# An encoder block's last stage: VectorE sums the next weight tile ahead of the second low part of the current one

## The chip, the cores and the metric

One Trainium2 chip, one core of it. The metric is device time of one execution in microseconds. Two runs of the kernel before are at hand, and one of them was also profiled.

## The reference

An encoder block on x (1, 512, 2048) in float32: RMS norm, one input projection, two attention mixers (a sliding-window one with sinks, 16 heads of 64, and a latent one, 8 heads of 128 + 64), each gated by SiLU. The part that the change touches is the end:

```python
mixed = jnp.concatenate([out_a, out_b], axis=-1)     # (1, 512, 2048)
x = x + jnp.einsum('bsc,cd->bsd', mixed, w_out)      # w_out (2048, 2048)
return rms_norm(x, final_norm_w)
```

## The kernel before, in words

Each engine has its own program, with an order written out by hand, and waits on semaphores for the others. Numbers are float32; a product of two matrices is done as three matmuls (`three`, L1341 to L1345) over a high part of each operand (rounded to fp32r by ScalarE) and a low part (the value minus the high part, by VectorE or GpSimd): high x high, low x high, high x low. The activations have 16 tiles of 128 features by 512 tokens (`mixed`), which are the stationary operand in blocks of 128 x 128; a matmul streams 512 columns of a weight.

Columns 0 to 1023 of the output projection are computed straight from `w_stream`. Columns 1024 to 2047 are computed from `w_pairs` with fewer products, by sums of blocks of weights and of activations. `w_pairs` has 16 tiles of 1 MB, each of four blocks of 128 x 512; the kernel goes through them in `VISITS` = 16 visits, v = 0 to 15. What happens to tile v:

- SyncE starts its transfer to `t_raw[v % 2]`; there are two such buffers. For v from 2 on (L312 to L315) it waits until both low parts of visit v - 2 are done:

```python
sp.wait_ge(t_low[0], v - 1)
sp.wait_ge(t_low[1], v - 1)
sp.dma_start(t_raw[v % 2][:, :, :], w_pairs[v, :, :, :]).then_inc(t_landed[v % 2], 16)
```

- VectorE, `part_sums(v)`: waits for the landing (L1212), then takes blocks 0 and 1 minus (plus, from v = 8 on) blocks 2 and 3 in place, 128 x 1024 (L1213). From v = 8 on a second sum of 128 x 512 follows (L1216).
- ScalarE, `part_high(v, g)` (L691 to L708), for two groups: g = 0 is block 3 (v below 8) or blocks 2 and 3 (v from 8 on), g = 1 is blocks 0 and 1. For v below 8, g = 0 waits for the landing alone, g = 1 for the first sum; for v from 8 on both groups wait for sums, g = 0 for both of them. Each also waits until TensorE has used the buffer `t_hi[v % 2]` of visit v - 2 (`t_used`), or for `m_done` at v = 9.
- VectorE, `part_low(v, g)` (L1218 to L1221): waits for `part_high(v, g)`, and subtracts: 128 x 1024, but 128 x 512 for g = 0 below v = 8.
- TensorE: for v below 8, six matmuls when group 0 is low (L1341 and on, called from `m`), twelve when group 1 is. From v = 8 to 13, twelve (`m5`, `m1`) and twelve (`m6`, `m7`). Visits 14 and 15 are done together, 48 matmuls in all, in an order by which banks are finished; the first after `m1(14, 0)` needs `part_low(15, 0)`.

VectorE's program around this is a list of calls: `unit_sums`, `unit_low`, `pair_sums`, `pair_low` prepare sums of the activations, `residual` adds finished columns to y, then comes the loop over the visits. Between visit 8 and visit 9 stand eight sums of banks into y (`add`, L1234), which TensorE's visit 8 waits for in part. After visit 15 come the last sums, the norm's root and scaling, and the stores. GpSimd meanwhile multiplies finished parts of y by the final norm's gain (`gained`, L393), when ScalarE has squared them.

Of the kernel before, what the change touches and what calls it, by code (L numbers as in the profile page):

```python
# [100 lines left out]
def build(nc, w_stream, w_pairs, x_t, x_nat, gains, final_w, tables, out):  # L101
    with ExitStack() as ctx:
# [123 lines left out]
        u_at = [(r_rstd, r_rstd + 3 * KB), (r_rstd + 6 * KB, r_rstd + 9 * KB), (r_kr, r_kr + 3 * KB)]  # L226
        u_at += [(r_mixed + 6 * KB * n, r_mixed + 6 * KB * n + 3 * KB) for n in range(4)] + [(r_mixed + 24 * KB, r_kr + 6 * KB)]
        u_hi = [at(f"u_hi{j}", [P, 3, 256], F32R, o) for j, (o, _) in enumerate(u_at)]
        u_lo = [at(f"u_lo{j}", [P, 3, 256], F32R, o) for j, (_, o) in enumerate(u_at)]
        fw = [at(f"fw{n}", [P, SEQ], F32, o) for n, o in enumerate((r_ckv + 6 * KB, r_mixed + 28 * KB, r_mixed + 30 * KB, r4 + 32 * KB))]  # L230

# [12 lines left out]
        def part_slots(v, g):  # L244
            return slice(0, 2) if g == 1 else slice(3, 4) if v < 8 else slice(2, 4)

        def dead(mx):

            pair = mx[:, :, :].rearrange("p k c -> p (k c)")[:, P:P + 768].rearrange("p (a b c) -> p a b c", a=2, b=3)
            return pair[:, :, 0:3:2, :]  # L250
# [529 lines left out]
        def _(dve):  # L780
# [412 lines left out]
            def pair_sums(j):  # L1193

                if j < 7:
                    dve.wait_ge(w_used, WO0 + 9 + j)
                else:
                    dve.wait_ge(o_done, 8)
                if j >= 2:
                    dve.wait_ge(p_low, j - 1)  # L1200
                even, odd = by_tile(mixed, 2 * j), by_tile(mixed, 2 * j + 1)
                dve.tensor_tensor(p_sum[:, j % 2, 0, :, :], even[:, :, 1, :], even[:, :, 0, :], ALU.subtract).then_inc(p_summed, 1)
                dve.tensor_tensor(p_sum[:, j % 2, 1, :, :], odd[:, :, 0, :], odd[:, :, 1, :], ALU.subtract).then_inc(p_summed, 1)  # L1203

            def pair_low(j):
                dve.wait_ge(p_high, j + 1)
                dve.tensor_tensor(dead(mx_lo[j]), p_sum[:, j % 2, :, :, :], dead(mx_hi[j]).bitcast(F32), ALU.subtract).then_inc(p_low, 1)

            def part_sums(v):

                raw = t_raw[v % 2]
                dve.wait_ge(t_landed[v % 2], 16 * (v // 2) + 16)  # L1212
                dve.tensor_tensor(raw[:, 0:2, :], raw[:, 0:2, :], raw[:, 2:4, :], ALU.subtract if v < 8 else ALU.add).then_inc(t_summed, 1)  # L1213
                if v >= 8:
                    dve.wait_ge(t_summed, 2 * v - 7)
                    dve.tensor_tensor(raw[:, 2, :], raw[:, 2, :], raw[:, 3, :], ALU.add).then_inc(t_summed, 1)  # L1216

            def part_low(v, g):  # L1218
                dve.wait_ge(t_high, 2 * v + g + 1)
                s = part_slots(v, g)  # L1220
                dve.tensor_tensor(t_lo[v % 2][:, s, :], t_raw[v % 2][:, s, :], t_hi[v % 2][:, s, :].bitcast(F32), ALU.subtract).then_inc(t_low[g], 1)  # L1221
# [52 lines left out]
            for t in range(TOK):  # L1274
                residual(1, t)
            pair_sums(7)
            part_sums(2)
            part_low(1, 0)
            pair_low(7)
            part_low(1, 1)  # L1280
            for v in range(2, 9):
                part_low(v, 0)
                part_low(v, 1)
                part_sums(v + 1)

            dve.wait_ge(y_landed, 32)
            for q in range(2):
# [8 lines left out]
            part_sums(10)  # L1296
            for v in range(10, VISITS):
                part_low(v, 0)
                part_low(v, 1)
                if v < VISITS - 1:  # L1300
                    part_sums(v + 1)

            def scaled(n, t, last, gained):
                dve.wait_ge(o_root, n + 1)
                dve.reciprocal(fin[:, t, 2:3], fin[:, t, 1:2]).then_inc(o_recip, 1)
                dve.wait_ge(o_recip, n + 1)
                ys = y[:, t, SEQ * last:SEQ * last + SEQ]
                dve.scalar_tensor_tensor(out=ys, in0=ys, scalar=fin[:, t, 2:3], op0=ALU.mult, in1=fw[last][:, :], op1=ALU.mult)
                dve.wait_ge(o_gained, gained)
                ys = y[:, t, SEQ * (5 - last):SEQ * (5 - last) + SEQ]  # L1310
                dve.tensor_scalar(ys, ys, fin[:, t, 2:3], None, ALU.mult).then_inc(o_scaled, 1)
# [550 lines left out]
```

## Time and profile before

| | us |
|---|---|
| median of two runs | 689.8 (689.49 and 690.11) |
| the profiled execution | 690.11 |
| its span, from first to last instruction | 688.3 |

Times within the profile are microseconds from the span's start. PE is TensorE's matmuls, PEld its weight loads, DVE VectorE, ACT ScalarE, POOL GpSimd, SP SyncE. A name with a q behind it (SPq) is that engine's sequencer, where a transfer is issued. In the timelines a row is: start, duration, engine, line, operation, what it writes and reads with its shapes, how many instructions the row merges, and in brackets how long the engine was idle before it and what ended that.

### The profile page before, as it was taken

To read this page: it belongs to the slowest core of one execution; us is meant where nothing else is said; L and a number is where in the kernel's file an instruction comes from. 1 tells how busy PE (TensorE), PEld (TensorE's weight loads), DVE (VectorE), ACT (ScalarE), POOL (GpSimd) and SP (SyncE) were. 2 spreads that over 40 slices of the span, in tenths; PEclk is the share of its full clock that TensorE was granted. 3 is DMA by queue.
4 is the path that set the end of the run, shared out by engine and by line. 5 is a ranking of instruction groups with operands and counts; after the bars stand their busy time and mean duration, and the time that the engine had idled before them with its cause. 6 is when DMAs were issued, how large, how long until landed. Compare 5 with 4: busy or idle time off the path is not lost.

```text
span 688.3 us, 8810 instructions
## 1 busy us (share of the span) xinstructions
PE 659.9 (96%) x3126; PEld 550.3 (80%) x3126; DVE 444.2 (65%) x720; ACT 331.8 (48%) x622; POOL 274.0 (40%) x132
## 2 busy tenths in 40 slices
PE   9999999999999999999999999999999999798973
PEld 8888888888888888888888889888888887576752
DVE  6858041978864544654545668776528599669765
ACT  6832132313144554664745477678644334433335
POOL 0044442544163344244353257667775630401101
PEclk9999999999999999999999999999999999999988
DMA  8732222332131321222123121220237224663415
GB/s 292 266 123 92 92 92 91 96 118 92 62 122 63 122 92 62 92 92 93 62 91 119 65 93 62 93 69 25 91 101 282 92 93 161 230 252 138 180 62 245
DMA packets 22169, 81.96 MB, mean 119 GB/s; under 512 B 2417, under 2 KB 2673, under 8 KB 20081
## 3 DMA queue, kind: packets, MB, share of 16 engines
q1 hardware_dynamic: 18000, 73.41, 30.8%
q10 hardware_dynamic: 4128, 8.02, 3.4%
q8 instruction: 25, 0.41, 0.2%
q14 instruction: 16, 0.12, 0.1%
HBM read 77.22 MB, written 4.19 MB: 118 GB/s over the span
## 4 chain that ended last, share of the span: by engine, by line
PE 80%; DVE 12%; DMA 3%; ACT 2%; issue 2%; DVEq 0%; SPq 0%; ACTq 0%
PE bank L1341 23%; PE bank L1344 23%; PE bank L1345 23%; DVE t_lo L1221 4%; DMA t_raw<-w_pairs 3%; DVE t_raw L1213 2%; PE bank L1606 1%; ACT t_hi L708 1%; DVE y L1234 1%; DVE u_sum L1187 1%; DVE p_sum L1203 1%; PE bank L1485 1%; PE bank L1495 1%; DVE t_raw L1216 1%; PE bank L1371 1%
## 5 line engine op out<-in xcount | busy, mean ns | idle before, releaser
L328 POOL TENSOR_TENSOR w_lo<-w_raw,w_hi 128x1024 fp32r<-128x1024 f32 x84 | 205.4, 2450 | 271.5 <-ACT w_hi L421 271.3
L1341 PE MATMUL bank<-x_hi,w_hi 128*128 128x512 f32 x496 | 193.7, 391 | 0.0
L1344 PE MATMUL bank<-x_hi,w_lo 128*128 128x512 f32 x496 | 193.3, 390 | 0.0
L1345 PE MATMUL bank<-x_lo,w_hi 128*128 128x512 f32 x496 | 193.2, 390 | 0.0
L421 ACT ACTIVATE w_hi<-w_raw 128x1024 fp32r<-128x1024 f32 x93 | 98.1, 1055 | 130.4 <-PE bank L1341 110.7
L1345 PEld LDWEIGHTS bank<-x_lo,w_hi 128*128 128x128 f32 x496 | 93.1, 188 | 19.7
L1341 PEld LDWEIGHTS bank<-x_hi,w_hi 128*128 128x128 f32 x496 | 93.2, 188 | 18.7 <-DVE mixed L1039 0.2
L1344 PEld LDWEIGHTS bank<-x_hi,w_lo 128*128 128x128 f32 x496 | 93.2, 188 | 18.1
L393 POOL TENSOR_TENSOR y<-y,fw 128x512 f32<-128x512 f32 x12 | 20.0, 1687 | 105.5 <-ACT junk L681 78.1
L708 ACT ACTIVATE t_hi<-t_raw 128x1024 fp32r<-128x1024 f32 (+1 forms) x32 | 29.4, 946 | 49.6 <-DVE t_raw L1216 31.8
L1341 PE MATMUL bank<-w_hi,mx_hi 128*128 128x512 f32 x128 | 50.3, 393 | 0.0
L1345 PE MATMUL bank<-w_lo,mx_hi 128*128 128x512 f32 x128 | 49.9, 390 | 0.0
L1344 PE MATMUL bank<-w_hi,mx_lo 128*128 128x512 f32 x128 | 49.9, 390 | 0.0
L1221 DVE TENSOR_TENSOR t_lo<-t_raw,t_hi 128x1024 fp32r<-128x1024 f32 (+1 forms) x32 | 37.3, 1188 | 14.3 <-ACT t_hi L708 14.3
L519 ACT ACTIVATE bank<-pa,st_a 128x128 f32<-128x128 f32 x64 | 22.8, 357 | 43.0 <-DVE st_a L953 43.0
L1341 PE MATMUL bank<-t_hi,u_hi 128*128 128x512 f32 x48 | 20.4, 425 | 14.0 <-DVE t_lo L1221 11.5
L968 DVE TENSOR_TENSOR pta_lo<-bank,pta_hi 128x512 fp32r<-128x512 f32 x16 | 11.1, 691 | 32.1 <-ACT pta_hi L526 32.0
L1345 PEld LDWEIGHTS bank<-w_lo,mx_hi 128*128 128x128 f32 x128 | 24.0, 188 | 5.0
L856 DVE TENSOR_TENSOR t<-bank,sin_r 32x512 f32<-32x512 f32 x40 | 27.5, 687 | 0.5
L1341 PEld LDWEIGHTS bank<-w_hi,mx_hi 128*128 128x128 f32 x128 | 24.0, 188 | 4.7
L1344 PEld LDWEIGHTS bank<-w_hi,mx_lo 128*128 128x128 f32 x128 | 24.1, 188 | 4.7
L1341 PE MATMUL bank<-t_hi,mx_hi 128*128 128x512 f32 x64 | 26.1, 407 | 1.6 <-DVE t_lo L1221 1.4
(239 smaller groups left out, 1227.4 us busy)
## 6 DMA issues: line engine op xcount, KB each, us to landing
w_raw<-w_stream SPq DMA_DIRECT2D x93, 512.0 KB, 3.3
t_raw<-w_pairs SPq DMA_DIRECT2D x15, 1024.0 KB, 4.8
y<-x_nat ACTq DMA_DIRECT2D x4, 1024.0 KB, 6.1
out<-y SPq DMA_DIRECT2D x8, 512.0 KB, 3.1
xs<-x_t SPq DMA_DIRECT2D x4, 512.0 KB, 5.6
mixed<-x_t SPq DMA_DIRECT2D x4, 512.0 KB, 5.9
t_raw<-w_pairs ACTq DMA_DIRECT2D x1, 1024.0 KB, 7.6
fw<-final_w ACTq DMA_DIRECT2D x4, 256.0 KB, 4.7
```

The source lines that it names most:

```text
L328: pool.tensor_tensor(w_lo[:, s % HL, :], w_raw[:, s % RAW, :], w_hi[:, s % HL, :].bitcast(F32), ALU.subtract)\
L393: pool.tensor_tensor(y[:, t, cols], y[:, t, cols], fw[n][:, :], ALU.mult).then_inc(o_gained, 1)
L421: act.activation(w_hi[:, s % HL, :], w_raw[:, s % RAW, :], ACT.Copy).then_inc(w_hi_ready, 1)
L519: act.activation(B[4][:, P * k:P * k + P], pa[:, slot, k, :], ACT.Exp, bias=st[:, 1, k:k + 1], scale=A_SCALE, accum_out=st[:, 3, k:k + 1])
L708: act.activation(t_hi[v % 2][:, s, :], t_raw[v % 2][:, s, :], ACT.Copy).then_inc(t_high, 1)
L856: ins = dve.tensor_tensor(t2[32 * q:32 * q + 32, :], src[32 * o:32 * o + 32, :], sin[32 * q:32 * q + 32, :], ALU.mult)
L968: dve.tensor_tensor(pta_lo[:, :], B[6][:, :], pta_hi[:, :].bitcast(F32), ALU.subtract).then_inc(a_pt_lo, 1)
L1213: dve.tensor_tensor(raw[:, 0:2, :], raw[:, 0:2, :], raw[:, 2:4, :], ALU.subtract if v < 8 else ALU.add).then_inc(t_summed, 1)
L1221: dve.tensor_tensor(t_lo[v % 2][:, s, :], t_raw[v % 2][:, s, :], t_hi[v % 2][:, s, :].bitcast(F32), ALU.subtract).then_inc(t_low[g], 1)
L1341: ins = pe.matmul(dst, ah, bh, start=start, stop=False, skip_group_check=goes_on)
L1344: pe.matmul(dst, al, bh, start=False, stop=False, skip_group_check=goes_on)
L1345: return pe.matmul(dst, ah, bl, start=False, stop=stop, skip_group_check=goes_on)
```

## The change

In the vector engine's program `part_sums(v + 1)` is put between the two low parts of visit v, for v = 2 to 8 and v = 10 to 14; `part_sums(2)` is put behind `pair_low(7)`. Visit 9 stays as it was. No other engine's program is changed.

```diff
@@ -1274,14 +1274,14 @@
             for t in range(TOK):
                 residual(1, t)
             pair_sums(7)
-            part_sums(2)
             part_low(1, 0)
             pair_low(7)
+            part_sums(2)
             part_low(1, 1)
             for v in range(2, 9):
                 part_low(v, 0)
+                part_sums(v + 1)
                 part_low(v, 1)
-                part_sums(v + 1)
 
             dve.wait_ge(y_landed, 32)
             for q in range(2):
@@ -1296,9 +1296,9 @@
             part_sums(10)
             for v in range(10, VISITS):
                 part_low(v, 0)
-                part_low(v, 1)
                 if v < VISITS - 1:
                     part_sums(v + 1)
+                part_low(v, 1)
```

## Rows read from the trace of the kernel before

**Rows 1.** The page, busy time by engine: us (share of the span) x instructions

```profile
PE 659.9 (96%) x3126; PEld 550.3 (80%) x3126; DVE 444.2 (65%) x720; ACT 331.8 (48%) x622; POOL 274.0 (40%) x132
```

**Rows 2.** Waits from 565 to 690 us: total, times, longest

```profile
DVE t_lo L1221 <- ACT t_hi L708: 14.3, 13, 4.0
PE bank L1341 <- DVE t_lo L1221: 12.9, 8, 5.0
...
DVE t_raw L1213 <- DMA t_raw<-w_pairs: 4.6, 4, 1.6
```

**Rows 3.** Windows: busy us (instructions) by engine, then granted clock, DMA share, GB/s

```profile
627.20:658.40 31.20, 30.31 (x134) 24.78 (x133) 25.40 (x24) 11.38 (x14) 4.12 (x2) 1.00 0.49 168
664.20:668.20 4.00, 3.97 (x9) 3.10 (x10) 2.39 (x3) 0.00 (x0) 0.00 (x0) 0.50 0.00 0
```

**Rows 4.** Timeline of VectorE, a visit from 8 on, and visit 15's lows

```profile
642.91 1.22 DVE L1213 TENSOR_TENSOR t_raw<-t_raw 128x1024 f32<-128x1024 f32 x1
644.17 0.69 DVE L1216 TENSOR_TENSOR t_raw<-t_raw 128x512 f32<-128x512 f32 x1
645.98 2.36 DVE L1221 TENSOR_TENSOR t_lo<-t_raw,t_hi 128x1024 fp32r<-128x1024 f32 x2 [1.13 <-ACT t_hi L708]
648.26 1.22 DVE L1213 TENSOR_TENSOR t_raw<-t_raw 128x1024 f32<-128x1024 f32 x1
...
662.95 2.36 DVE L1221 TENSOR_TENSOR t_lo<-t_raw,t_hi 128x1024 fp32r<-128x1024 f32 x2 [1.12 <-ACT t_hi L708]
```

**Rows 5.** Timeline of TensorE, three matmuls that had waited

```profile
624.44 0.80 PE L1341 MATMUL bank<-t_hi,u_hi 128*128 128x512 f32 x1 [2.53 <-DVE y L1234]
...
641.92 0.50 PE L1341 MATMUL bank<-t_hi,u_hi 128*128 128x512 f32 x1 [0.89 <-DVE t_lo L1221]
...
664.23 0.79 PE L1341 MATMUL bank<-t_hi,u_hi 128*128 128x512 f32 x1 [5.01 <-DVE t_lo L1221]
```

**Rows 6.** The tile `t_raw`, 560 to 690 us: its 15 transfers from SyncE

```profile
DMA to landing us min/median/max: 4.6/4.8/8.0
```

**Rows 7.** The chain that ended last, in order of time, two transfers

```profile
607.60 4.67 DMA t_raw<-w_pairs
...
653.76 6.08 DMA t_raw<-w_pairs
```

**Rows 8.** Timeline of VectorE, a visit below 8

```profile
612.29 1.23 DVE L1213 TENSOR_TENSOR t_raw<-t_raw 128x1024 f32<-128x1024 f32 x1 [1.28 <-DMA t_raw<-w_pairs]
613.43 0.69 DVE L1221 TENSOR_TENSOR t_lo<-t_raw,t_hi 128x512 fp32r<-128x512 f32 x1
614.65 1.23 DVE L1221 TENSOR_TENSOR t_lo<-t_raw,t_hi 128x1024 fp32r<-128x1024 f32 x1 [0.53 <-ACT t_hi L708]
```

**Rows 9.** Timeline of VectorE, the instructions where the walk is anchored

```profile
584.26 1.21 DVE L1221 TENSOR_TENSOR t_lo<-t_raw,t_hi 128x1024 fp32r<-128x1024 f32 x1
...
590.45 2.28 DVE L1221 TENSOR_TENSOR t_lo<-t_raw,t_hi 128x1024 fp32r<-128x1024 f32 x1 [0.25 <-ACT t_hi L708]
593.60 1.35 DVE L1213 TENSOR_TENSOR t_raw<-t_raw 128x1024 f32<-128x1024 f32 x1 [0.87 <-DMA t_raw<-w_pairs]
...
623.11 4.86 DVE L1234 TENSOR_TENSOR y<-y,bank 128x512 f32<-128x512 f32 x8
...
635.51 2.31 DVE L1213 TENSOR_TENSOR t_raw<-t_raw 128x1024 f32<-128x1024 f32 x1
637.85 1.66 DVE L1216 TENSOR_TENSOR t_raw<-t_raw 128x512 f32<-128x512 f32 x1
```

**Rows 10.** Timeline of SyncE, the issues of transfers 4 and 11

```profile
592.80 0.33 SPq L315 DMA_DIRECT2D t_raw<-w_pairs  x1
...
630.32 0.33 SPq L315 DMA_DIRECT2D t_raw<-w_pairs  x1
```

**Rows 11.** Timeline of GpSimd from 575 us

```profile
590.35 7.45 POOL L393 TENSOR_TENSOR y<-y,fw 128x512 f32<-128x512 f32 x4 [27.33 <-DMA fw<-final_w]
634.84 4.12 POOL L393 TENSOR_TENSOR y<-y,fw 128x512 f32<-128x512 f32 x2 [37.04 <-ACT junk L681]
```

## The prediction

> **What bounds the kernel now.** I read the page's first lines, then the waits of the last 125 us, then the vector engine's timeline of that stretch, then the chain that ended last. The page says that TensorE is busy for 96% of the span [rows 1]; that share averages over stages, and the edit touches only the last one, the sixteen visits of the weight pairs (from about 578 us to 664 us, with the sums into y and the stores behind them). There TensorE does wait: 12.9 us before matmuls for `t_lo` of the vector engine [rows 2]. The vector engine in turn waited 14.3 us for ScalarE's `t_hi` and only 4.6 us for transfers [rows 2]. So in this stage DVE, ACT and the transfers turn round at nearly the pace of TensorE.
>
> The matmul pitch, from 134 records in 30.31 busy us, is about 0.227 us [rows 3]. A visit below 8 has 18 matmuls, 4.1 us; one from 8 on has 24, 5.45 us. The vector engine's visit from 8 on reads: sums at 642.91 and 644.17, a wait of 1.13 us for ScalarE, two lows at 645.98, the next sums at 648.26 [rows 4]. That is 5.35 us, as good as TensorE's 5.45. What ends last is the last low of group 0: `part_low(15, 0)` starts at 662.95, takes half of 2.36 us, ends at about 664.18, and the matmul that waited 5.01 us starts at 664.23 [rows 4, 5]. Everything behind it (48 matmuls less the three of m1(14, 0), the sums, the stores) is fixed work of about 24 us. So I ask when `part_low(15, 0)` ends after the change.
>
> **What the change moves.** No instruction is added or removed; on DVE `part_sums(v + 1)` goes ahead of `part_low(v, 1)`. Two things hang on that. The wish: ACT can start `part_high(v + 1, ...)` while DVE still has a low to do, which would cover the 1.13 us. The price: `part_sums(v + 1)` begins with a wait for the landing of transfer v + 1, and DVE runs in order, so `part_low(v, 1)` now stands behind that landing. The sync engine issues transfer v + 2 only when both lows of v are done (L313 to L315, one buffer of two each). Hence transfer v + 2 can't start before transfer v + 1 has landed and been summed. Before, transfer v + 2 left while v + 1 was in flight or landed, and had a whole visit to land. After, there is a closed ring for each visit: landing, sums, `part_low(v, 1)`, issue, landing.
>
> Its terms. The landing takes 4.6 to 8.0 us from issue, median 4.8 [rows 6]; two that the chain shows took 4.67 and 6.08 us [rows 7]. I take 4.8; the bounds stay 4.67 and, as the mean over the ring, 5.1 (eleven transfers of which three take 6.08 us would have about that mean). The sums of a visit below 8 hold DVE from 612.29 to 613.43, 1.14 us; the low of 1024 elements that follows takes 1.23 us [rows 8]. Semaphore hops: 0.02 from landing to sums, and 0.07 from a low's end to the issue (a low of 590.45 + 2.28 = 592.73 us, the issue at 592.80) [rows 9, 10]. Ring below 8: 4.80 + 0.02 + 1.14 + 1.23 + 0.07 = **7.26 us**. From 8 on both sums stand in it: 642.91 to 644.17 is 1.26, and 0.61 for the second (its 0.69 less the overlap of about 0.08 that back-to-back instructions show), so 4.80 + 0.02 + 1.87 + 1.20 + 0.07 = **7.96 us** [rows 4]. Both are above TensorE's 4.1 and 5.45, above the old DVE visit, and ACT's work fits inside: `part_high` of group 0 and 1 is over before the next landing. So the 1.13 us wait vanishes and a longer one for the transfer takes its place.
>
> The first edit (`part_sums(2)` behind `pair_low(7)`): the same four instructions stand ahead of `part_low(1, 1)`, which ended at 584.26 + 1.21 = 585.47 us and then released transfer 3 [rows 9]. I cost it at plus 0.1, with bounds of minus 0.6 and plus 0.7 (one 512-element low either way); `part_low(1, 0)` gets about a microsecond earlier, but group 1 of the visit follows `part_low(1, 1)` as before, so nothing is gained.
>
> The walk, with L(n) for the landing of transfer n:
> L(3) = 593.6 as before (`part_sums(3)` starts there after a wait for it) [rows 9], plus 0.1. `part_sums(3)` 1.28 (its 1.35 less overlap), then `part_low(2, 1)`. GpSimd multiplies y by the final gain from 590.35 for 7.45 us, to 597.8 [rows 11]; this low met it before and took 2.28 us instead of 1.2 [rows 9]; it still meets it. I take 2.28; without it 1.14 is saved. End 597.2, issue 597.3, where it was 592.80 [rows 10]: **+4.5 us**.
> L(4) = 602.1; four rings of 7.26: L(8) = 631.1; one of 7.96: L(9) = 639.1. Then `part_sums(9)` and `part_low(8, 1)`, 0.02 + 1.87 + 1.14, and the eight sums into y begin at 642.1; they began at 623.11 [rows 9]: **+19.0 us**.
> The eight sums, both lows of visit 9 and `part_sums(10)` are in the old order and transfer 10 is long in: unchanged. So transfer 11, issued at 630.32 before [rows 10], leaves at 649.3; L(11) = 654.1. GpSimd's other pair of gains (4.12 us at 634.84) [rows 11] made `part_sums(11)` take 2.31 and 1.66 us, 2.07 us over its usual sum [rows 9]. They hang on the sums into y and ACT's squares, move by the same 19 us, and still meet `part_sums(11)` (gains about 653.8 to 657.9); between nothing and 2.07 I take 2.07. L(12) = 654.1 + 7.96 + 2.07 = 664.2; three rings: L(15) = 688.0.
> From L(15) to the end of `part_low(15, 0)`: 0.02, sums 1.95, ACT's `part_high(15, 0)` 1.07 with hops, low 1.2, in all 4.33 with its hops, so 692.4 us, against 664.18: **+28.2 us**. In parts: +4.5 at the start, 14.5 for the rings up to 9, 9.2 from there.
>
> The profiled execution took 690.11 us (span 688.3), 0.3 above the median of 689.8. 690.1 + 28.2 = **718.3 us**, 4.1% more.
>
> **Does TensorE stay hidden?** At full clock it does 5.45 us in rings of 7.96 and so idles 2.5 us in each. Half clock is in this trace: after an idle stretch of 2.53 us a matmul at 624.44 begins a run of 6 at that rate, after 5.01 us a run of 9, with the granted clock at 0.50 (1.2 GHz) over the latter stretch [rows 3, 5]; pitch there 0.43 us, a loss of 0.2 each. Nine at half clock cost 1.8 us, and 5.45 + 1.8 = 7.3 is still below 7.96 (below 8: 4.1 + 1.8 = 5.9 of 7.26). So I cost the clock at nothing, with plus or minus 1.8 at the last start. The Trainium skill ("TensorE: Matmul & The Clock Gate", section "HAM oscillation — how this bites in real kernels") speaks against calling this free: where each tile's matmuls are shorter than the wait for the next tile's transfer, it describes the clock as falling in every tile, and the lost clock as added to the time. By that rule the loss would come on top, as priced in the first rival; this trace shows two such falls and a return after each.
>
> **Rivals.**
> *The clock falls and doesn't come back.* TensorE then has 24 x 0.427 = 10.25 us in a ring of 7.96 and becomes the bound; that begins at 2.5 / 0.2 = 12 or more matmuls at half clock in a visit. Visit 8 would end near 651.2 us, visits 9 to 13 take 51.2, the last 48 matmuls 20.5: 722.9 instead of 676.6 us, so **736 us**. For: idle in every ring of the size that began the first fall. Against: 6 and 9 of them in a row are what the trace shows, and work waiting at half clock closes the idle gap by itself.
> *Not slower: the transfers don't close the ring.* If a transfer were in by the time its sums come up, the 1.13 us would go, TensorE would run its visits at 5.45, and its stalls of 0.89 and 5.01 us [rows 5] and the 1.8 us of half clock behind the latter would go: 690.1 - 7.7 = **682.4 us**, 1.1% less. It decides where a transfer takes less than 5.45 - 3.16 = 2.3 us from issue to landing (below visit 8: 4.1 - 2.46 = 1.6). The shortest is 4.6 [rows 6]. For it only the idea that some other wait already lets transfer v + 2 go; the code has none.
> *The ring closes only from visit 10 on*, because slack ahead of it absorbs the first ones: +9.2 us, **699 us**. But at L(4) DVE already waits for transfers, and there is no second buffer to build slack in.
>
> **How the numbers follow.** Forecast 0.87; the clock 0.07; no ring 0.03; ring from 10 only 0.03. What a measurement of this kernel can tell from no change is about 2%, 13.8 us. The forecast's own range: eleven landings at 4.67 take off 1.4, no meeting with GpSimd 3.2, the start 0.6: 713; landings of 5.1 add 3.3, the clock at the end 1.8, the start 0.6: 724. Toward the clock case I widen to 727, and 712 below. Slower by over 2% (above 703.6) in the first two cases, 0.95 with a little for the mixed ones; within 2% 0.04; faster 0.01.
>
> **What would show it.** Right: SyncE's issues of transfers 4 to 9 stand 7.3 us apart and those of 12 to 15 8 us apart, each 0.07 us behind a low that directly follows sums; DVE's waits for ACT's `t_hi` shrink and its waits for the transfer grow from 4.6 us to some 25 to 35; ACT's and TensorE's busy time stay; TensorE idles 2 to 3 us a visit; the eight sums begin near 642 and `part_low(15, 0)` ends near 692. Wrong: if transfers still overlap a low of the visit before, if TensorE runs without gaps at half clock, or if landings with one transfer in flight are not near 4.8 us.

## The result, and the profile after

The changed kernel takes 718.24 us (the median of two executions, 717.88 and 718.60), against 689.8: ratio 1.0408, interval 1.0383 to 1.0433. The profiled execution is a third one. It took 716.37 us with a span of 714.6, so it lies 1.9 us under the median; readings of the trace are compared with the profiled 690.11 of before, a difference of 26.3 us. Of the two executions of e8 below, one was disturbed (950.4 us with a mean granted clock of 0.66) and is left out.

The waits from 565 us to the end, in us total, times and longest, against [rows 2]:

```profile
DVE t_raw L1213 <- DMA t_raw<-w_pairs: 43.8, 12, 4.4
...
PE bank L1341 <- DVE t_lo L1221: 31.4, 14, 5.4
...
DVE t_lo L1221 <- ACT t_hi L708: 4.0, 2, 2.9
```

VectorE waited 14.3 us for ScalarE and waits 4.0 now: the wish of the change (less waiting for ScalarE) is met. It waited 4.6 us for transfers and waits 43.8, and TensorE's wait for `t_lo` went from 12.9 to 31.4. The chain in order of time shows the ring, one visit after the other:

```profile
610.43 4.94 DMA t_raw<-w_pairs
615.37 0.02 issue
615.39 1.22 DVE t_raw L1213
616.62 1.15 DVE t_lo L1221
617.77 0.02 issue
617.78 0.02 SPq L314
617.80 0.03 issue
617.83 4.85 DMA t_raw<-w_pairs
```

From issue to issue is 7.40 us: landing, sums, the low of group 1, and the sync engine goes on at once. A line that begins with DMA is a transfer, from its issue to its landing. The chain of the kernel before held four transfers of this stage, two of them in [rows 7]; this one holds twelve. VectorE's timeline at the places where the walk of the prediction was anchored (start, duration, instruction, merged count, idle before), against [rows 8, 9] and [rows 4]:

```profile
593.55 2.90 DVE L1221 TENSOR_TENSOR t_lo<-t_raw,t_hi 128x1024 fp32r<-128x1024 f32 x2
...
615.39 1.22 DVE L1213 TENSOR_TENSOR t_raw<-t_raw 128x1024 f32<-128x1024 f32 x1 [4.43 <-DMA t_raw<-w_pairs]
616.54 1.82 DVE L1221 TENSOR_TENSOR t_lo<-t_raw,t_hi 128x1024 fp32r<-128x1024 f32 x2
...
640.79 4.87 DVE L1234 TENSOR_TENSOR y<-y,bank 128x512 f32<-128x512 f32 x8
...
652.80 2.09 DVE L1213 TENSOR_TENSOR t_raw<-t_raw 128x1024 f32<-128x1024 f32 x1 [0.66 <-DMA t_raw<-w_pairs]
...
662.53 1.23 DVE L1213 TENSOR_TENSOR t_raw<-t_raw 128x1024 f32<-128x1024 f32 x1 [3.60 <-DMA t_raw<-w_pairs]
...
670.35 1.23 DVE L1213 TENSOR_TENSOR t_raw<-t_raw 128x1024 f32<-128x1024 f32 x1 [3.52 <-DMA t_raw<-w_pairs]
```

The row at 616.54 is `part_low(v, 1)` and `part_low(v + 1, 0)` back to back: neither waits for ScalarE. The idle time now stands ahead of the sums, with the transfer as its releaser. The eight sums into y begin at 640.79 instead of 623.11, and the sums from visit 12 on are 7.8 to 8.0 us apart. The matmul that waits for `part_low(15, 0)`, against [rows 5]:

```profile
690.56 0.79 PE L1341 MATMUL bank<-t_hi,u_hi 128*128 128x512 f32 x1 [5.43 <-DVE t_lo L1221]
```

664.23 before, 690.56 now: 26.3 us, all of the difference of the two profiles. Behind it the time is the same within 0.1 us. The chain reaches this matmul by way of two lows in a row, `part_low(14, 1)` and `part_low(15, 0)`:

```profile
686.21 1.24 DVE t_raw L1213
687.47 0.69 DVE t_raw L1216
688.16 2.36 DVE t_lo L1221 x2
```

### The profile page after: what moved, and what is told of

It is laid out like the page before. It is cut to its first block, busy times and chain, and to the rows that moved or that the text cites. A ratio compares the mean times of both kernels' runs of the same rounds, so it can differ in the third digit from the quotient of the medians.

```text
span 714.6 us, 8810 instructions
## 1 busy us (share of the span) xinstructions
PE 665.7 (93%) x3126; PEld 553.4 (77%) x3126; DVE 443.8 (62%) x720; ACT 332.0 (46%) x622; POOL 272.6 (38%) x132
## 4 chain that ended last, share of the span: by engine, by line
PE 77%; DVE 11%; DMA 8%; issue 1%; ACT 1%; DVEq 0%; SPq 0%; ACTq 0%
PE bank L1341 23%; PE bank L1344 22%; PE bank L1345 22%; DMA t_raw<-w_pairs 8%; DVE t_lo L1221 3%; DVE t_raw L1213 3%; PE bank L1606 1%; DVE y L1234 1%; DVE u_sum L1187 1%; DVE p_sum L1203 1%; PE bank L1485 1%; PE bank L1495 1%; DVE t_raw L1216 1%; PE bank L1592 1%; PE bank L1593 1%
## 5 line engine op out<-in xcount | busy, mean ns | idle before, releaser
L393 POOL TENSOR_TENSOR y<-y,fw 128x512 f32<-128x512 f32 x12 | 18.0, 1519 | 134.2 <-ACT junk L681 108.0
L1341 PE MATMUL bank<-t_hi,mx_hi 128*128 128x512 f32 x64 | 28.8, 450 | 24.9 <-DVE t_lo L1221 24.9
L1213 DVE TENSOR_TENSOR t_raw<-t_raw 128x1024 f32<-128x1024 f32 x16 | 20.4, 1278 | 43.8 <-DMA t_raw<-w_pairs 43.8
L1341 PEld LDWEIGHTS bank<-t_hi,mx_hi 128*128 128x128 f32 x64 | 13.3, 208 | 32.3 <-DVE t_lo L1221 29.7
L1221 DVE TENSOR_TENSOR t_lo<-t_raw,t_hi 128x1024 fp32r<-128x1024 f32 (+1 forms) x32 | 35.2, 1120 | 4.0 <-ACT t_hi L708 4.0
```

The lines of the kernel that those rows point to most:

```text
L393: pool.tensor_tensor(y[:, t, cols], y[:, t, cols], fw[n][:, :], ALU.mult).then_inc(o_gained, 1)
L1341: ins = pe.matmul(dst, ah, bh, start=start, stop=False, skip_group_check=goes_on)
```

## The experiments

Theory A is the closed ring. B is that TensorE's clock or work makes up part of the loss. C is that the order of VectorE's instructions costs by itself, whatever the transfers do.

**e1, the first loop alone.**

```diff
             pair_sums(7)
-            part_sums(2)
             part_low(1, 0)
             pair_low(7)
+            part_sums(2)
             part_low(1, 1)
             for v in range(2, 9):
                 part_low(v, 0)
+                part_sums(v + 1)
                 part_low(v, 1)
-                part_sums(v + 1)
```

> Only the part of the change up to visit 8 (the early edit and the loop v = 2 to 8); visits 10 to 15 in the old order. Theory A (each visit closes a ring: landing, sums, low of group 1, issue, landing): the eight sums into y begin near 641 us as in the changed kernel (640.8) against 623.1, and from there the old pace holds, so +17.7 us: 707.5, between 705 and 710. DVE waits for transfers before sums some 4.3 us a visit up to visit 9 and under 2 after it. Theory B (the later half clock and TensorE's idle stretches make the loss): the loss up to visit 9 would be smaller than 14, since TensorE ran mostly at full clock there.

708.63 us, ratio 1.0268 (1.0251 to 1.0285), 18.9 us above the runs of before beside it (689.69). In its profile the eight sums begin at 641.93, 18.8 us later than before, and the last low of group 0 begins at 682.12, 19.2 us later, so nearly the whole loss is made ahead of the eight sums. Behind them part sums come 5.35 us apart again (661.76, 667.11, 672.46).

**e2, the second loop alone.**

```diff
             for v in range(10, VISITS):
                 part_low(v, 0)
-                part_low(v, 1)
                 if v < VISITS - 1:
                     part_sums(v + 1)
+                part_low(v, 1)
```

> Only the part for visits 10 to 14. Theory A: the eight sums begin at 623.1 as before, then 8.6 us are lost (26.3 of the profiled pair less 17.7): 698.5, between 697 and 701; the two parts add up to the whole within 2 us. Issues of transfers 13, 14, 15 stand 7.9 us apart. A rival by which only the sum of both closes anything (a late start that pushes the second part into other traffic) has this run within 3 us of before.

698.79 us, ratio 1.0143 (1.0119 to 1.0167), 9.1 us above before. 18.9 + 9.1 = 28.0, and the whole change costs 28.4: the parts add up. VectorE's timeline of e2:

```profile
644.22 1.22 DVE L1213 TENSOR_TENSOR t_raw<-t_raw 128x1024 f32<-128x1024 f32 x1 [3.58 <-DMA t_raw<-w_pairs]
652.21 1.23 DVE L1213 TENSOR_TENSOR t_raw<-t_raw 128x1024 f32<-128x1024 f32 x1 [3.69 <-DMA t_raw<-w_pairs]
660.06 1.23 DVE L1213 TENSOR_TENSOR t_raw<-t_raw 128x1024 f32<-128x1024 f32 x1 [3.55 <-DMA t_raw<-w_pairs]
667.93 1.23 DVE L1213 TENSOR_TENSOR t_raw<-t_raw 128x1024 f32<-128x1024 f32 x1 [3.57 <-DMA t_raw<-w_pairs]
```

Rings of 7.99, 7.85 and 7.87 us, where 7.96 was worked out.

**e8 and e11, the ring closed in another way: the old VectorE order, and SyncE waits for the sums.**

```diff
             for v in range(2, VISITS):
                 sp.wait_ge(t_low[0], v - 1)
                 sp.wait_ge(t_low[1], v - 1)
+                if v > 3:
+                    sp.wait_ge(t_summed, v if v < 9 else 2 * v - 8)
                 sp.dma_start(t_raw[v % 2][:, :, :], w_pairs[v, :, :, :]).then_inc(t_landed[v % 2], 16)
```

> The kernel before with the old VectorE order; only SyncE waits, from transfer 4 on, also until the sums of visit v - 1 are done before it issues transfer v. Theory A: the ring is closed without the low in it, 4.80 + 0.02 + 1.22 + 0.07 = 6.1 us below visit 8 and 6.85 from 8 on, against 4.2 and 5.35: about +10 us to the eight sums and +7 after them, so 703 to 710. Theory C: the instruction order on VectorE is what costs, so within 3 us of 690.

> The same kernel as e8, since one of its two runs was disturbed (its granted clock was 0.66): with the rings of 6.1 and 6.85 us that e8's profile shows, 704 to 707. If it is near 690, e8's profiled run was the odd one.

e8 took 705.48 us, e11 705.47 (ratio 1.0232, 1.0214 to 1.0250). No instruction of VectorE was moved, and 16.3 us are lost. e11's chain in order of time:

```profile
607.93 4.78 DMA t_raw<-w_pairs
612.74 1.24 DVE t_raw L1215
613.99 0.03 SPq L316
614.04 4.83 DMA t_raw<-w_pairs
618.90 1.24 DVE t_raw L1215
```

612.74 to 618.90 is 6.16 us, for 6.1 expected: the ring without the low in it. So the cost is in what a transfer waits for. Against C, this is the strongest run.

**e5, the transfers halved.** Only blocks 0 and 1 are transferred; blocks 2 and 3 keep what the first two tiles left there.

```diff
-                sp.dma_start(t_raw[v % 2][:, :, :], w_pairs[v, :, :, :]).then_inc(t_landed[v % 2], 16)
+                sp.dma_start(t_raw[v % 2][:, 0:2, :], w_pairs[v, :, 0:2, :]).then_inc(t_landed[v % 2], 16)
```

> The changed kernel, with transfers 2 to 15 cut to blocks 0 and 1 (512 KB instead of 1 MB); blocks 2 and 3 keep what the first two tiles left there, so that part of the projection is computed from other numbers. Theory A: a 512 KB transfer lands in about 3.3 us (the weight stream's median), so each of the eleven rings shrinks by 1.5 us: 718 - 16.5 = 701.5, between 698 and 705. Theory C (order alone): the transfer's length does not matter as long as it is hidden, within 3 us of 718.

705.11 us, 13.1 below the changed kernel and just outside the 698 to 705 expected. The chain shows why it is not 16.5:

```profile
596.04 3.66 DMA t_raw<-w_pairs
602.16 3.50 DMA t_raw<-w_pairs
608.12 3.52 DMA t_raw<-w_pairs
614.10 3.67 DMA t_raw<-w_pairs
620.22 3.93 DMA t_raw<-w_pairs
```

A half transfer lands in 3.5 to 3.9 us (median 3.7), not in the 3.3 of the weight stream that I took. The five rows have a mean of 3.66, so each of ten rings is 1.14 shorter. The eleventh transfer, the one with the wait of 0.66 us, can give back only these 0.66, and transfer 3 landed after 6.46 us instead of 7.10. The sum is 718.2 - 11.4 - 0.7 - 0.6 = 705.5. The loss follows the landing time, as A has it; what was off is my figure for the half transfer.

**e6, half transfers with the ring open.** As e5, but blocks 0 and 1 have three places and blocks 2 and 3 one.

```diff
+        t_back = t_raw[0][:, 2:4, :]
+        t_front = [t_raw[0][:, 0:2, :], t_raw[1][:, 0:2, :], t_raw[1][:, 2:4, :]]
...
+            for v in range(3, VISITS):
+                sp.wait_ge(t_low[0], v - 2)
+                sp.wait_ge(t_low[1], v - 2)
+                sp.dma_start(t_front[v % 3], w_pairs[v, :, 0:2, :]).then_inc(t_landed[v % 3], 16)
```

> The changed order and half transfers as in e5, with three places for blocks 0 and 1 and one for blocks 2 and 3 in the same 16 KB, so transfer v + 3 waits for the lows of v. Part of the projection is computed from other numbers, as in e5. Theory A: the ring is open, the time falls below e5 by what is left of the ring above TensorE's pace: 683 to 692. Theory C: no lower than e5 (701).

677.90 us, ratio 0.9828 (0.9790 to 0.9866). The same VectorE order as in e5 and, but for transfer 1, which is halved too, the same bytes; one place more for blocks 0 and 1, and 27.2 us less. VectorE's waits for transfers before sums are down to 0.4 us. It lies 5 us below the range, and the share of each cause in that is open. e6 has less to transfer than the kernel before, so its distance to that kernel is not a gain of the order.

**e7, fewer matmuls in ten visits,** v = 2 to 6 and 9 to 13; `lows` is false in these.

```diff
                 ins = pe.matmul(dst, ah, bh, start=start, stop=False, skip_group_check=goes_on)
                 if frees_chunk:
                     ins.then_inc(w_used, int(frees_chunk))
+                if not lows:
+                    return ins
                 pe.matmul(dst, al, bh, start=False, stop=False, skip_group_check=goes_on)
```

> The changed kernel with the product low x high left out in visits 2 to 6 and 9 to 13, a third of the matmuls of these. Theory A: TensorE is hidden in the ring, so nothing moves before the last low of group 0: 717 to 719.5, and it may even lose a us if the clock is lower at the end. Theory B (half clock or TensorE's own work is part of the loss): 6 or 8 matmuls less in ten visits are 1.4 to 1.8 us each at full clock, so 700 to 706.

The kernel as built goes further than its expectation says: the early return skips both products with a low part, so these visits keep high x high alone, and 140 matmuls (two thirds of them) are gone instead of 70. What B foresees is then twice as large, some 30 us. Measured: 718.56 us, with the changed kernel at 718.24. Nothing is gained. The windows of e7 (stretch, busy us and instructions of PE, PEld, DVE, ACT, POOL, granted clock, DMA share, GB/s):

```profile
600.00:640.00 40.00, 17.84 (x39) 12.32 (x40) 16.14 (x17) 8.75 (x10) 0.00 (x0) 0.63 0.40 143
640.00:690.00 50.00, 26.65 (x69) 17.70 (x67) 32.88 (x33) 13.36 (x16) 3.48 (x2) 0.64 0.34 126
```

and of the changed kernel:

```profile
600.00:640.00 40.00, 25.17 (x98) 18.69 (x96) 18.30 (x19) 8.99 (x11) 0.00 (x0) 0.96 0.36 132
640.00:690.00 50.00, 37.23 (x141) 28.69 (x141) 33.64 (x34) 14.95 (x18) 3.52 (x2) 0.88 0.36 126
```

In e7 the granted clock falls from 0.96 and 0.88 to 0.63 and 0.64, which is 1.2 GHz for most of the stretch, and the time stays. So B falls: in this ring neither TensorE's work nor its clock is on the path, with the reduced work of e7 at least. The full work wholly at half clock was not tried. In part the changed kernel itself shows it: in two of its visits eight or nine matmuls in a row ran at half clock (granted clock 0.50 over 626.60 to 629.40 and over 667.30 to 670.30), and the issues around them, 625.14 and 633.10, 665.70 and 673.52, stand 7.96 and 7.82 us apart like the others.

**e3, the changed order with another release.** From v = 2 on the sum of blocks 0 and 1 goes into `t_sum[v % 2]`, the bytes of `t_lo`, and a transfer waits for the sums and the low of group 0 of visit v - 2.

```diff
                 sp.wait_ge(t_low[0], v - 1)
-                sp.wait_ge(t_low[1], v - 1)
+                if v < 4:
+                    sp.wait_ge(t_low[1], v - 1)
+                else:
+                    sp.wait_ge(t_summed, v - 1 if v - 2 < 8 else 2 * (v - 2) - 6)
...
+                if 2 <= v < 9:
+                    dve.wait_ge(t_used, 2 * v - 2)
+                elif v == 9:
+                    dve.wait_ge(m_done, 6)
+                elif v > 9:
+                    dve.wait_ge(t_used, 2 * v - 4)
+                dst = raw[:, 0:2, :] if v < 2 else t_sum[v % 2][:, :, :]
```

> The changed order kept, but from visit 2 on the sum of blocks 0 and 1 is written into the bytes of t_lo (free once TensorE has used visit v - 2), so that a transfer is released by the sums and the low of group 0 and no longer by the low of group 1. The VectorE order is that of the changed kernel, with a wait for TensorE moved from ScalarE's high part to the sums. Theory A: transfer v + 2 now leaves before transfer v + 1 has landed, the ring opens, DVE's waits for transfers fall from 43.8 us to under 12, time 694 to 702. Theory C (the order by itself starves TensorE, since the low of group 1 is late, whatever the transfers do): stays above 710.

705.07 us, ratio 1.0226 (1.0209 to 1.0243): 13 us back, but 3 us above the range. VectorE's waits for transfers did go, to 3.6 us. What came in their place is in its timeline:

```profile
613.21 1.23 DVE L1226 TENSOR_TENSOR t_sum<-t_raw 128x1024 f32<-128x1024 f32 x1 [2.62 <-PE bank L1359]
614.35 1.22 DVE L1235 TENSOR_TENSOR t_lo<-t_sum,t_hi 128x1024 fp32r<-128x1024 f32 x1
615.49 0.68 DVE L1235 TENSOR_TENSOR t_lo<-t_raw,t_hi 128x512 fp32r<-128x512 f32 x1
618.77 1.23 DVE L1226 TENSOR_TENSOR t_sum<-t_raw 128x1024 f32<-128x1024 f32 x1 [2.60 <-PE bank L1359]
```

A second ring of the same kind. The sums of visit v + 1 now wait for TensorE to finish visit v - 1, and `part_low(v, 1)`, which lets TensorE start on group 1 of visit v, stands behind them. Twelve matmuls (2.7 us), a hop, sums, low: 5.56 us from 613.21 to 618.77, against the 4.1 that TensorE's work takes. I had priced this at 0.4 to 1 us a visit, and the turn is 1.5 us longer than TensorE's work.

**e4, the same release in the old order.** The edit of e3, on the kernel before; against e3:

```diff
             for v in range(2, 9):
                 part_low(v, 0)
-                part_sums(v + 1)
                 part_low(v, 1)
+                part_sums(v + 1)
```

and so in the loop from 10 on and ahead of it.

> The same release by group 0 in the old order. Theory A: transfers leave 1.2 us earlier in each visit and no ring exists in either kernel, so 684 to 690, at most a little below before; it would be below e3, because there the low of group 1 waits behind sums that wait for TensorE (0.4 to 1 us a visit). If e3 comes out below this one, the order pays once transfers are out of the way.

688.61 us, ratio 0.9985 (0.9975 to 0.9994). The pair e3 and e4 differs in VectorE's order alone, by 16.5 us, and in neither are transfers late (VectorE waits 3.6 and 0.8 us for them before sums). Taken without the timeline this would speak for C; with it, it says that the order closes any ring in which something ahead of the moved sums depends on the low behind them.

**e9 and e10, a third place for whole tiles, in the new and in the old order.** The third place for blocks 0 and 1 is the 4 KB of `mixed` that is dead after `pair_sums(7)`; the gain vectors there move.

```diff
+        t_third = at("t_third", [P, 2, PART], F32, r_mixed + 28 * KB)
+        fronts = [t_raw[0][:, 0:2, :], t_raw[1][:, 0:2, :], t_third[:, :, :]]
+        places = [0, 1, 0, 2] + [(1, 0, 2)[v % 3] for v in range(VISITS - 4)]
...
+            def back_in(v):
+                sp.wait_ge(t_low[0], v - 1)
+                sp.dma_start(t_raw[v % 2][:, 2:4, :], w_pairs[v, :, 2:4, :]).then_inc(b_landed[v % 2], 16)
...
+            for v in range(4, VISITS):
+                sp.wait_ge(t_low[1], v - 2)
+                front_in(v)
+                back_in(v)
```

In e10 the same stands on the kernel before, with its order of calls.

> The changed VectorE order, whole tiles and the full computation, with the ring opened by memory: blocks 0 and 1 get a third place (4 KB a partition, in what the last two tiles of mixed leave, for which two gain vectors move and one is loaded at visit 10), and each tile comes in two transfers of 512 KB, of which the back one (blocks 2 and 3) is released by the low of group 0 and the front one by the low of group 1 of visit v - 3. Theory A: no transfer that the sums of visit v + 1 wait for is released behind them, so the ring is gone: DVE waits for transfers under 8 us in all, the eight sums into y begin before 623 us, time 678 to 687, below the kernel before. Theory C (the order itself costs): above 690.

> The same places and halves in the old order. Theory A: here too transfers are out of the way (the sums of visit 3 no longer wait until 593.6 us), but VectorE keeps its 1.13 us waits for ScalarE in each visit from 10 on, 5.35 us against TensorE's 5.45: 682 to 689, and 1 to 5 us above e9, which is what the order is worth once it closes no ring. If it is not above e9, the order is worth nothing even then.

e9 takes 681.87 us, ratio 0.9877 (0.9855 to 0.9899); e10 684.64, ratio 0.9924 (0.9907 to 0.9940). Nothing is left out of the computation in either. With the order of the changed kernel, which cost 4% with two places, the kernel is now 1.2% faster than before, and faster than the old order with the same three places by 2.8 us; the intervals of e9 and e10 don't overlap. VectorE waits for transfers before sums 4.5 + 4.2 us in all:

```profile
DVE t_third L1248 <- DMA t_raw<-w_pairs: 4.5, 3, 1.9
...
DVE t_raw L1248 <- DMA t_raw<-w_pairs: 4.2, 4, 2.4
DVE t_lo L1256 <- ACT t_hi L742: 3.6, 2, 2.4
```

which is just over the 8 us expected. The same waits of e10:

```profile
DVE t_lo L1256 <- ACT t_hi L742: 13.8, 13, 3.6
...
DVE t_raw L1248 <- DMA t_raw<-w_pairs: 0.5, 2, 0.3
```

So each order has its own wait, and both are small once memory allows it.

**e12, the third place, old order up to visit 8, new order from 10.** Against e10:

```diff
             for v in range(10, VISITS):
                 part_low(v, 0)
-                part_low(v, 1)
                 if v < VISITS - 1:
                     part_sums(v + 1)
+                part_low(v, 1)
```

> The third place of e9 and e10, old order up to visit 8, new order for visits 10 to 14. In the profiles e10 begins the eight sums 0.9 us before e9 (620.1 against 621.1), and e9 then needs 2.9 us less to the last low of group 0 (36.2 against 39.1). Theory A (the order pays only from visit 10 on, where it covers the 1.13 us wait): both gains add, 680.5 to 682, level with or up to 1 us below e9 and 3 to 4 below e10. If the order paid in the first loop, this would be 1 to 2 us above e9.

680.34 us, ratio 0.9865 (0.9848 to 0.9883), 4.3 below e10, just outside the ranges expected. The medians put it 1.5 below e9, but the ratios (0.9865 and 0.9877) overlap, so it is level with e9 and not shown to be better. Its eight sums begin at 620.57, between e10's (620.12) and e9's (621.06), though up to there its order is e10's; so a difference of half a us at that place means nothing. The order is worth something from visit 10 on; in the first loop nothing was seen for it.

## Why the prediction was right, by its own steps

**The ring.** It was the step that decided, and it stands: the transfer of visit v + 2 leaves after the landing of v + 1 (chain of the changed kernel), the parts add up (e1, e2), the loss follows the landing (e5), goes when a place is added (e6, e9), and comes without the reorder when SyncE closes the ring (e8, e11). Below visit 8, the issues from 595.92 to 625.14 stand 7.21, 7.30, 7.40 and 7.31 us apart, for 7.26 worked out. From 12 on the issues at 657.79, 665.70, 673.52 and 681.46 stand 7.91, 7.82 and 7.94 us apart, for 7.96. Landings in the ring were 4.63 to 4.94 us, for 4.8 taken.

**The start.** Worked out at +4.5 us for the issue of transfer 4; it is 595.92 against 592.80, +3.1. The part that is off is the landing of transfer 3, taken at 593.7 and measured at 592.4: it landed 7.1 us after its issue instead of 8.0, and this execution runs 0.45 us ahead before the change begins. The low that meets GpSimd was slowed as taken: 2.90 us for two lows at 593.55, where 1.8 is usual, of which 2.2 to 2.3 are the first. This is the term that was mis-sized, and it carries over to the sums at 640.79 (+17.7 for +19.0). In e1, whose VectorE program is the same up to there, the eight sums began at 641.93, for 642.1 worked out. There transfer 3 landed as early (592.9), but its sums met GpSimd too:

```profile
592.90 2.19 DVE L1213 TENSOR_TENSOR t_raw<-t_raw 128x1024 f32<-128x1024 f32 x1 [3.59 <-DMA t_raw<-w_pairs]
```

So about a us of this term differs from one execution to the next, by what meets GpSimd's instructions, and the forecast took the landing too late and the sums too short.

**The rest.** From the sums to the last low of group 0, +8.7 for +9.2. `part_sums(11)` did meet GpSimd's gains: 2.09 us instead of 1.2, and its second sum 1.66 instead of 0.69. One step was wrong on its path and right in size. From the last landing to the end of `part_low(15, 0)` I counted 4.33 us, with ScalarE's high part of 1.07 us between the sums and the low. In the changed order `part_low(14, 1)` stands there and covers the high part; the chain goes through the two lows, 4.3 us from the landing at 686.2 to 690.52. In all the walk gave 692.4 for the end of `part_low(15, 0)` and the profile has 690.5. That the median came out at 718.24, on the 718.3 forecast, is thus partly luck: the profiled execution is 1.9 us below both, so the error of the walk and the distance of this execution from the median cancel. Over the five executions on record the changed kernel takes 716.37 to 718.60 us, so to hit one median within 0.1 us is luck in any case.

**What would show it.** VectorE's waits for transfers were forecast at 25 to 35 us and are 43.8; that figure had no working behind it. Eleven waits of 3.5 to 4.4 us and one of 0.66 would have been easy to add up ahead of time: a ring of 7.26 us less 2.95 of sums and lows is 4.3. TensorE's pauses were forecast at 2 to 3 us a visit; they are 1.45 to 3.02 us from 603.11 to 625.12, and 0.48 to 2.19 at 665.68, 673.50 and 681.44, where the visits have more matmuls.

**TensorE hidden.** Right as to time, and with half clock in it: e7 shows that with a third of the matmuls in these visits even 0.63 of the clock over the stretch costs nothing. But "6 and 9 in a row" was too low; the changed kernel has a run of ten from 642.12, behind an idle 4.67 us. The Trainium skill's rule ("TensorE: Matmul & The Clock Gate", section "HAM oscillation — how this bites in real kernels") has the clock fall where a tile's matmuls are shorter than the wait for the next transfer. Whether the clock falls, e7's windows agree with it (0.63 and 0.64). In the changed kernel it did not fall in every visit (0.96 and 0.88); there the 4.1 us of matmuls in a visit are longer than TensorE's pauses of about 3 us. Whether the lost clock adds to the time, e7 does not agree: 718.56 us against 718.24, since the ring doesn't pass through TensorE.

**The rivals.** The clock as bound: e7 against it. No ring: the trace against it, though its price was not far off as a target; e9 with the ring opened gets to 681.9 where 682.4 was worked out for transfers that are never late, by another sum of gains. Ring only from 10 on: e1 against it.

## What to carry to other kernels

Before moving an instruction that begins with a wait ahead of another one in an in-order queue, write down what the overtaken instruction releases, and follow that to the waited-for event. If it leads back there in the next turn, each turn costs the whole round trip: here landing 4.8 + sums 1.2 + low 1.2 us, instead of about 4.3 (in the kernel before, the sums at 598.81 and 615.89 are four visits apart). The same order was a gain of 2.8 us as soon as 4 KB a partition of memory, and a release by halves, took the transfer out of the round; so an order and a buffer count are to be tried together.

## What the runs showed that I had not expected

TensorE's granted clock fell in the middle of work and not only at the end of a pause: it is 1.00 (2.4 GHz) over 665.70 to 667.10 and 0.50 (1.2 GHz) over 667.30 to 670.30. The changed kernel's TensorE, timeline from 665.68:

```profile
665.68 0.50 PE L1341 MATMUL bank<-t_hi,mx_hi 128*128 128x512 f32 x1 [2.13 <-DVE t_lo L1221]
...
666.94 0.42 PE L1345 MATMUL bank<-t_lo,mx_hi 128*128 128x512 f32 x1
667.17 0.62 PE L1341 MATMUL bank<-t_hi,mx_hi 128*128 128x512 f32 x1
667.59 0.63 PE L1344 MATMUL bank<-t_hi,mx_lo 128*128 128x512 f32 x1
```

After a pause of 2.13 us six matmuls ran at the full pitch of 0.23 us, and the seventh at 0.43, though nothing had paused in between. After pauses of 2.92 and 3.02 us, at 610.41 and 617.81, no such row followed. A pause's length by itself did not tell here whether the clock would fall.

Two transfers of 512 KB side by side, as in e9, land in 4.7 us by the median of those to `t_raw` and 5.2 of those to `t_third`, no sooner to speak of than one of 1 MB (4.8), while one of 512 KB alone lands in 3.7 (e5). Splitting a tile bought an earlier release of its places, not a shorter landing.
